# One block for u and v, later loads of x, turns by TensorE and banks by age in a fused decoder layer on eight cores

### What is the reference?

```python
D_MODEL = 1024; SEQ = 2048; D_A = D_B = 512; D_FF = 4096; CHUNK = 128
mod = silu(c) @ w_ada + b_ada
sh1, sc1, gt1, sh2, sc2, gt2 = split(mod, 6)
h = rmsnorm(x, g_mix) * (1.0 + sc1) + sh1
u, v, bg, cg, hin = split(h @ w_in, [512, 1024, 1536, 2048])
u = gelu(u)
v = rmsnorm(gelu(v).reshape(..., 8, 64), g_v)
a_out = u * chunk_spatial_mix(v, w_s, b_s)
y_conv, new_conv = short_conv(cg * hin, conv_prev, w_conv)
x = x + gt1 * (concatenate([a_out, bg * y_conv]) @ w_out)
h2 = rmsnorm(x, g_ffn) * (1.0 + sc2) + sh2
x = x + gt2 * (square(relu(h2 @ w_ff1)) @ w_ff2)
y = rmsnorm(x, g_final)
```

### Which lines change?

The weights of u and v become one block in SBUF, loaded in two halves of k with DRAM rows of 4 KB; the loads of x for tiles 1 and 2 wait for later transfers; TensorE takes u and v of tile 0 by these halves, and u of tile 1 whole. The banks of the first tiles are dealt out anew, and three rings of banks are turned instead of being set. The turns of tiles 2 to 7 of the second stage go from the DMA to TensorE, between the two halves of ff2 of the tile before. The orders of some ScalarE, VectorE and GpSimd steps change with it. For the last half tile the product with the final gain is made ahead of the row's statistic, and the last scaling is shared by VectorE and ScalarE and stored by one transfer.

```diff
+    def turn_to(self, first, without=None):
+        n = self.i % len(self.ring)
+        self.ring, self.i = first + [b for b in self.ring[n:] + self.ring[:n] if b != without], 0
...
-XT_BANKS = (5, 6, 7, 2)
-U_BANKS = ((3, 4), (0, 1), (3, 4))
-V_BANKS = ((2, 5), (6, 7), (3, 4))
+XT_BANKS = (5, 6, 5, 6)
+U_BANKS = (3, 4)
+V_BANKS = ((2, 7), (5, 6), (3, 4))
...
-BY_DMA = tuple(range(2, NT))
...
+        def v_part(i, j, hf):
+            if hf == 0:
+                home["v", i, j], before = banks.fixed(V_BANKS[i][j], vg_done, (i, j))
+                pe.wait_ge(*before)
+            pe.wait_ge(uv_in[hf], 0)
+            for n in (2 * hf, 2 * hf + 1):
+                pe.wait_ge(hT_dve if n % 2 else hT_act, ("x", i, n))
+            for k in range(4 * hf, 4 * hf + 4):
+                eng.matmul(home["v", i, j], lhsT=a_h3(i)[:, k, rows(j)], rhs=win["v"][:, k, :], start=(k == 0), stop=False)
...
+        first_transposes(0, 0)
         ada_cols(2)
-        first_transposes(0, 0)
+        first_transposes(0, 1)
         u_part(0, 0)
-        first_transposes(0, 1)
+        v_part(0, 0, 0)
+        v_part(0, 1, 0)
         ada_cols(3)
-        first_transposes(1, 0)
-        u_part(0, 1)
-        first_transposes(1, 1)
-        u_part(1, 0)
-        u_part(1, 1)
         spread_cols(2)
         spread_cols(3)
-        v_open(0, 0)
-        v_open(0, 1)
-        spatial_setup()
+        u_part(0, 1)
+        first_transposes(1, 0)
+        v_part(0, 0, 1)
+        v_part(0, 1, 1)
+        first_transposes(1, 1)
+        u_whole(1)
+        v_open(1, 0)
+        v_open(1, 1)
         a_transposes(2, 0)
         a_transposes(2, 1)
-        v_open(1, 0)
-        v_open(1, 1)
+        u_whole(2)
         ada_cols(0)
+        spatial_setup()
         first_weights()
-        u_whole(2)
         ada_cols(1)
...
-        banks.ring, banks.i = [0, 1, 2, 3, 4, 5, 6], 0
+        banks.turn_to([], 7)
         ada_cols(5)
         for i in range(3, NT):
+            if i == 5:
+                banks.turn_to([7])
             v(i, 0)
...
         for i in range(NT):
+            if i == 1:
+                banks.turn_to([], 7)
             for f in range(32):
                 ff1(i, f)
...
             elif i < NT - 1:
                 ff2(i, 0, 0, 0, 512)
                 ff2(i, 0, 1, 512, 512)
+                b_transposes(i + 1, 0)
+                b_transposes(i + 1, 1)
                 ff2(i, 1, 0, 0, 512)
                 ff2(i, 1, 1, 512, 512)
...
+            else:
+                c_of(7, 2)
+                c_of(7, 3)
+                tap0(7, 2)
                 b_h_out(0, 0)
                 b_h_out(0, 1)
+                tap0(7, 3)
...
             elif i < NT - 1:
+                b_h_out(i + 1, 0)
+                b_h_out(i + 1, 1)
                 y_squares(i, 0)
                 y_squares(i, 1)
...
+                if (i, f) == (1, 0):
+                    y_out_of(0, 0, 0)
+                    y_out_of(0, 0, 1)
+                    y_out_of(0, 1, 0)
+                if (i, f) == (1, 1):
+                    y_out_of(0, 1, 1)
...
             elif i < NT - 1:
+                b_normed(i + 1, 0)
+                b_normed(i + 1, 1)
                 y_out_of(i, 0, 0)
-                b_normed(i + 1, 0)
                 y_out_of(i, 0, 1)
-                b_normed(i + 1, 1)
...
                 y_added(7, 1, 0, 0, 512, ("x2", 7, 0, 1))
+                last_weighted(0, 0, 512)
                 y_added(7, 1, 1, 512, 256, ("x2", 7, 1, 0))
+                last_weighted(1, 512, 256)
                 last_sum(1, 1)
+                last_mean()
                 y_added(7, 1, 2, 768, 256, ("x2", 7, 1, 1))
-                last_sum(1, 2)
-                last_scaled(1, 2)
+                last_weighted(2, 768, 256)
+                last_root_times()
...
-        def load_u(hf):
+        def load_uv(hf):
             ks = slice(4 * hf, 4 * hf + 4)
-            eng.dma_start(out=win["u"][:, ks, :], in_=win_src[:, ks, 0:512]).then_inc(*win_in["u hi" if hf else "u"].up(0, 16))
+            eng.dma_start(out=win_uv[:, ks, :], in_=win_src[:, ks, 0:1024]).then_inc(*uv_in[hf].up(0, 16))
...
-        load_u(0)
+        load_uv(0)
         ada(3)
-        load_u(1)
+        load_uv(1)
...
-        load_win("v")
         ada(0)
...
-            if i in (1, 2):
-                sp.wait_ge(ada_in[i - 1], i + 1)
+            if i == 1:
+                sp.wait_ge(ada_in[1], 3)
+            elif i == 2:
+                sp.wait_ge(uv_in[1], 0)
...
-        def turn(i, j):
-            sp.wait_ge(hb_done, ("B", i, j))
-            sp.wait_ge(ps_f1, (i - 2, 31))
-            eng.dma_start_transpose(out=b_h3(i)[:, :, rows(j)], in_=hb[j]).then_inc(*turned_in[j].up(i, 16))
...
-            if i + 1 in BY_DMA:
-                turn(i + 1, 0)
-                turn(i + 1, 1)
```

More of the change, by code:

```diff
@@ L80, in take @@
         return self.fixed(b, flag, key)
-WIN_COLS = {"u": 0, "v": 512, "B": 1024, "C": 1536, "h": 2048}
+WIN_COLS = {"B": 1024, "C": 1536, "h": 2048}
 BA_COL = {"u": 0, "C": 4, "h": 8, "B": 12}
@@ L151, in many @@
         return [t for t, _ in made], made[0][1]
-    win = {nm: take("win_" + nm, 4096, BF16)[0].rearrange("p (k n) -> p k n", k=8) for nm in "uvBCh"}
+    win_uv = take("win_uv", 8192, BF16)[0].rearrange("p (k n) -> p k n", k=8)
+    win = {nm: take("win_" + nm, 4096, BF16)[0].rearrange("p (k n) -> p k n", k=8) for nm in "BCh"}
+    win["u"], win["v"] = win_uv[:, :, 0:512], win_uv[:, :, 512:1024]
     wout, wout_off = take("wout", 8 * D, BF16)
@@ L324, in write_program @@
     ada_in = [flag("ada_in%d" % s) for s in range(3)]
-    win_in = {nm: flag("win_in_" + nm) for nm in "uvBCh"}
-    win_in["u hi"] = flag("win_in_u_hi")
+    win_in = {nm: flag("win_in_" + nm) for nm in "BCh"}
+    uv_in = [flag("uv_in%d" % hf) for hf in range(2)]
     wout_in = [flag("wout_in%d" % n) for n in range(2)]
@@ L337, in write_program @@
     small_out = flag("small_out")
-    turned_in = [flag("turned_in%d" % j) for j in range(2)]
     hist_out = flag("hist_out")
@@ L355, in write_program @@
     a_done, wo_done, row_done, s_done = flag("a_done"), flag("wo_done"), flag("row_done"), flag("s_done")
+    yw_done, ylast_done = flag("yw_done"), flag("ylast_done")
     bF_done, f_done, ty_done, y_done = flag("bF_done"), flag("f_done"), flag("ty_done"), flag("y_done")
@@ L443, in h_landed, with weights_landed @@
                 pe.wait_ge(s_done, "h1")
+        def weights_landed(nm):
+            if nm in "uv":
+                for hf in range(2):
+                    pe.wait_ge(uv_in[hf], 0)
+            else:
+                pe.wait_ge(win_in[nm], 0)
         def projection(ps, i, nm, c, o=0):
             h, w = a_h3(i), a_w(i)
-            pe.wait_ge(win_in[nm], 0)
-            if nm == "u":
-                pe.wait_ge(win_in["u hi"], 0)
+            weights_landed(nm)
             h_landed(i)
@@ L459, in u_part @@
                     if o == 0:
-                        pair, before = banks.fixed(U_BANKS[i][c // 2], ur_done, (i, c // 2))
+                        pair, before = banks.fixed(U_BANKS[c // 2], ur_done, (i, c // 2))
                         pe.wait_ge(*before)
@@ L490, in v_open @@
             pe.wait_ge(*before)
-            pe.wait_ge(win_in["v"], 0)
+            weights_landed("v")
             h_landed(i)
@@ L595, in spatial_setup @@
             for half in range(2):
-                ps, before = banks.fixed(3 + half, wmT_done, half)
+                ps, before = banks.take(wmT_done, half)
                 home["wst", half] = ps
@@ L738, in ff1 @@
             pe.wait_ge(ff1_in[p], 0)
[L739 to L743, removed]
+            pe.wait_ge(hT_act, ("B", i, 1))
             if i == 0:
@@ L819, in tensor_program @@
         bias_cols("C")
-        banks.ring, banks.i = [2, 5, 0, 6, 1, 7], 0
+        banks.ring, banks.i = [2, 7, 0, 5, 1, 6], 0
         for c in range(4):
@@ L828, in tensor_program @@
         c_of(1, 3)
-        banks.ring, banks.i = [3, 4, 1, 7, 2, 5, 0, 6], 0
+        banks.ring, banks.i = [3, 4, 1, 6, 2, 7, 0, 5], 0
         bias_cols("h")
@@ L933, in b_squares @@
                 act.wait_ge(x_in[b_x(i) + j], ("B", i))
[L934 to L937, removed]
+            act.wait_ge(ps_tr, ("B", i - 1, j) if i else ("A", 7, j))
             eng.activation(out=hb[j], in_=X[b_x(i) + j], func=AF.Square, accum_out=b_stat(i, j)[0]).then_inc(*sq_done.up(("B", i, j)))
@@ L954, in u_raw @@
             act.wait_ge(ps_u, (i, 2 * half + 1))
-            eng.activation(out=ur[i][:, half * 512:half * 512 + 512], in_=psum[U_BANKS[i][half]], func=AF.Copy).then_inc(*ur_done.up((i, half)))
+            eng.activation(out=ur[i][:, half * 512:half * 512 + 512], in_=psum[U_BANKS[half]], func=AF.Copy).then_inc(*ur_done.up((i, half)))
         def spread_rows(q):
@@ L1089, in scalar_program @@
         first_h(0, 0)
+        first_h(0, 1)
+        spread_rows(2)
+        spread_rows(3)
         a_squares(1, 0)
+        scale_x(1, 0)
         a_squares(1, 1)
```

(72 more changed lines are left out.)

### What did one profiled run look like?

One profiled execution on the slowest core, in us unless ns is written; L12 is line 12 of the kernel. 1 busy time (PEld: TensorE's weight loads), 2 busy tenths in 40 slices (PEclk: granted clock), 3 DMA queues, 4 the chain that ended last, 5 costly groups with the idle time before them and its releaser, 6 DMA issues.

```text
span 757.6 us, 15962 instructions; the slowest of 8 cores (754.3 to 757.6 us)
## 1 busy us (share of the span) xinstructions
PE 718.8 (95%) x5775; PEld 495.4 (65%) x5775; DVE 371.1 (49%) x801; ACT 267.8 (35%) x573; POOL 150.8 (20%) x159
## 2 busy tenths in 40 slices
PE   2789987999999999999999999999999999999996
PEld 2556775757576676845964864865865855855854
DVE  0315886676766665523443543533533533534523
ACT  4434543424243342522440540530531521521611
POOL 5123534553636344010020000000000000000000
PEclk9899999999999999999999999999999999999998
DMA  9999979999799469940301201201201211201001
GB/s 151 206 186 155 213 134 160 180 219 169 166 158 167 100 106 154 167 78 1 113 2 55 89 1 55 85 1 57 84 15 43 84 9 48 84 16 43 29 1 57
DMA packets 55010, 72.76 MB, mean 96 GB/s; under 512 B 14468, under 2 KB 42886, under 8 KB 54934
## 3 DMA queue, kind: packets, MB, share of 16 engines
q0 software_dynamic: 32320, 36.70, 34.5%
q1 hardware_dynamic: 22614, 35.04, 14.9%
HBM read 90.46 MB, written 14.86 MB: 139 GB/s over the span
## 4 chain that ended last, share of the span: by engine, by line
PE 85%; DMA 5%; DVE 5%; issue 3%; POOL 1%; ACT 1%; DVEq 0%; POOLq 0%; ACTq 0%
PE ps L747 30%; PE ps L755 26%; PE ps L452 9%; PE ps L590 7%; DMA win_v<-w_in 5%; PE ps L779 4%; PE ps L514 2%; DVE acc L1202 2%; PE ps L494 2%; PE ps L390 1%; PE ps L692 1%; PE ps L423 1%; POOL stat L1825 0%; DVE stat L1279 0%; DVE z L1202 0%
## 5 line engine op out<-in xcount | busy, mean ns | idle before, releaser
L747 PE MATMUL ps<-hT,wff 128*128 128x256 bf16 (+1 forms) x2048 | 230.4, 275 | 3.0 <-DVE tmpy L1199 1.7
L747 PEld LDWEIGHTS ps<-hT,wff 128*128 128x128 bf16 x2048 | 200.5, 98 | 31.8 <-issue 3.8
L755 PE MATMUL ps<-wff,f1T 128*128 128x512 bf16 (+1 forms) x928 | 194.6, 372 | 0.0
L1825 POOL TENSOR_TENSOR stat<-stat,mhalf 128x1 f32<-128x1 f32 (+1 forms) x64 | 59.1, 925 | 525.5 <-DVE stat L1205 525.3
L755 PEld LDWEIGHTS ps<-wff,f1T 128*128 128x128 bf16 x928 | 90.8, 98 | 101.4
L1057 ACT ACTIVATE rr<-ps,bF 128x256 f32<-128x256 f32 x256 | 117.5, 473 | 111.9 <-PE ps L747 64.8
L1199 DVE TENSOR_TENSOR f1T<-rr 128x256 bf16<-128x256 f32 x256 | 106.6, 425 | 78.6 <-ACT rr L1057 77.8
L1199 DVE TENSOR_TENSOR tmpy<-ps,gt1B 128x512 f32<-128x512 f32 (+1 forms) x33 | 22.3, 675 | 129.3 <-PE ps L755 109.5
L1068 ACT ACTIVATE tmpA<-X 128x1024 f32<-128x1024 f32 x14 | 14.8, 1058 | 153.5 <-DVE X L1199 153.5
L1853 POOL TENSOR_TENSOR X<-tmpx,X 128x512 f32<-128x512 f32 x32 | 42.0, 1320 | 25.0 <-DVE tmpx L1199 25.0
L1202 DVE SCALAR_TENSOR_TENSOR hb<-X,stat,g1B 128x1024 bf16<-128x1024 f32 x28 | 37.5, 1351 | 1.6 <-POOL stat L1825 1.6
(11 more groups left out here) (207 smaller groups left out, 652.2 us busy)
## 6 DMA issues: line engine op xcount, KB each, us to landing
wff<-w_ff POOLq DMA_DIRECT2D x16, 1024.0 KB, 21.2
ada<-w_ada POOLq DMA_DIRECT2D x12, 1024.0 KB, 24.2
X<-x_p SPq DMA_DIRECT2D x16, 512.0 KB, 9.1
y_p<-X SPq DMA_DIRECT2D x14, 512.0 KB, 2.8
x_scr<-X SPq DMA_DIRECT2D x12, 512.0 KB, 6.9
X<-x_scr SPq DMA_DIRECT2D x12, 512.0 KB, 3.8
wout<-w_out POOLq DMA_DIRECT2D x2, 1024.0 KB, 14.1
win_u<-w_in POOLq DMA_DIRECT2D x2, 512.0 KB, 21.1
```

The costliest lines, as they stand in the source:

```text
L747: ins = eng.matmul(ps[:, 0:w], lhsT=wff1[p][:, k, o:o + 128], rhs=h[:, k, 0:w], start=(k == 0), stop=(k == 7))
L755: ins = eng.matmul(ps[:, 0:w], lhsT=f1T[:, k, rows(j)], rhs=wff2[:, k, lo:lo + w], start=(k == 0), stop=(k == 31))
L1825: return eng.tensor_tensor(out=out, in0=in_, in1=mhalf[:, 0:n], op=ALU.pow)
```

### What were the times without the change?

| | |
|---|---|
| median of 3 runs | 759.17 us (758.6 to 759.17) |
| the profiled execution | 759.46 us |
| its span on the slowest core | 757.6 us (cores 754.3 to 757.6) |
| TensorE busy, share of the span | 718.8 us, 95% |
| VectorE, ScalarE, GpSimd busy | 371.1, 267.8, 150.8 us |
| TensorE busy in 0 to 60 us | 38.71 us |
| TensorE busy in 340 to 740 us | 398.27 us |
| last matmul ends, span ends | 750.57 us, 757.6 us |

### What did the forecast say?

After about 60 us TensorE, 95% busy, was taken to bound the kernel, transfers ahead of that. Terms -2 - 6 + 6.6 - 0.5 made about -2 us: 757.2 us, range 752.5 to 762.

### Did it help?

Slower: a run takes 1.0% more time than it did.

The changed kernel takes 767.57 us (median of 5 runs), against 759.17 us before, measured side by side: the ratio is 1.0103, with a 95% interval of 1.009 to 1.0116. It is slower by 1%, about 7.8 us.

A forecast was written before the change was run, and what follows sets the result against it.

The forecast's parts named there:

- the start, to the bias of u: Loading stage: u and v together in halves, the second landing some 6 us sooner; 2 us gained.
- waits for banks and evacuations: Middle: waits of 4.2, 2.3, 1.7 and 1.3 us; banks ordered by age and earlier draining gain 6 us.
- turns of tiles 2 to 7 by TensorE in place of the DMA: Feed-forward: sixteen TensorE turns per tile cost 1.1 us, six tiles add 6.6 us, and nothing is bought back.
- the end: Kernel's end: the last row sum and half of the last scaling leave the chain, about 0.5 us gained.
- some 6 us sooner: Start: estimated earlier landing of the second half of u and v, against v's 45.14 us, from bytes left in front.
- most of tile 1, u and turns included, moves behind that landing: Start: work the old order did while waiting for v now follows the second half's landing; no separate size given.
- strongest case for the other side: Late x cancels the start's gain, the 4.2 us wait moves, turns cost whole: about 762 us; chance of slower 0.24.

### Why was the prediction wrong?

The prediction was 757.2 us, 2 us faster; the kernel came out at 767.57 us against 759.17 us. Its sum had four terms (the start ends at the first product for u's bias column; the times measured are of the median one of the eight cores):

| term | predicted, us | measured, us |
|---|---|---|
| the start, to the bias of u | -2 | +8.6 |
| waits for banks and evacuations | -6 | -6.2 (the stretch from the start to ff1 -4.5, waits at tile edges of ff1 -1.7) |
| turns of tiles 2 to 7 by TensorE in place of the DMA | +6.6 | +5.3 |
| the end | -0.5 | -0.4 |

The measured terms are stretches of the median core and waits from the two traces, and sum to +7.3 us; the span of the median core grew by 7.2 us. One term failed, and it alone made the outcome. Without the start the prediction sums to +0.1 us, and with the old start and all the rest of the change the kernel took 760.42 us, a ratio of 1.0002 (0.999 to 1.0014) to the kernel before.

**The main cause is the joining of u and v in one block of weights.** With that joining alone put into the old start, the kernel took 768.34 us and the ratio to the kernel before went from 1.0002 to 1.0092 (1.0074 to 1.011), which is 0.90% of 759.8 us, or 6.8 us. The joining alone brought u's bias column to 75.6 us on the median core, from 67.4 us with the old start; the whole changed start brought it to 75.2 us. Before, u came first: its second half was there at 32.1 us, and from 29 to 45 us TensorE was busy for 12.83 of 16 us, 9.8 us of them with the turns of tile 1 and u of tiles 0 and 1, until v landed at 44.8 us. The wait for v was only 2.1 us, so there was little for an earlier v to win. With the block, u's second half comes only when as much of v has come too. In the old order it landed at 41.6 us, TensorE waited 13.7 us for the two halves, and was busy for 6.28 of those 16 us. Two things were not run: the block taken out of the changed start, and v moved ahead of u's second half by separate loads. So it stays open whether the cost is of the joining itself or of moving half of v ahead of u's second half, which comes with it.

**The late loads of x do not mend it, they move it.** The change holds x of tile 1 back until the second ada block (the second 512 columns of the modulation weights to be loaded) has landed, and x of tile 2 until the second half of u and v has. That brings this half forward to 37.02 us (with both loads of x released as before it landed at 40.15 us), but x of tile 1 then lands at 39.9 us instead of 27.0. TensorE stood 4.8 us for it with v of tile 0 ready behind, and was busy for 6.87 of the 16 us. That the two loads trade places agrees with what the Trainium skill says in "DMA: Bandwidth & Descriptors", section "Issuing engines are not separate DMA queues": transfers started by different engines interleave on the same 16 DMA engines. The traces agree: here the loads of x, started by SyncE, held up that half of u and v, started by GpSimd, by 3.1 us.

**So the step that failed was the start's gain of 2 us, read from the landing and not from the work in front of it.** The prediction compared the new landing with that of v alone and put u's later one at nothing. It saw that the second half would land "some 6 us sooner" than v had. That was right, and more: 37.0 against 44.8 us. It also said that "most of tile 1, u and turns included, moves behind that landing, and that is work the old order did while it waited". Then it counted a gain of 2 us without costing that sentence. The rows of the kernel before had the price: from 30.45 to 40.25 us TensorE had 9.8 us of turns and u almost without a gap. After the change the second half of u's weights landed 4.9 us later on the median core, and tile 1's turn began 13.9 us later on the slowest (44.35 against 30.45 us). Its strongest case for the other side let the start gain nothing and did not let it lose; by its own terms (the start 0, the waits -1.8 as 4.2 of the 6 us only move, the turns +6.6, the end -0.5) that case comes to 763.5 us, above the 762 us that it named and that ended the range.

**None of the repairs, all with the block kept, gave it back.** The changed kernel's ratio is 1.0103 (1.009 to 1.0116). Releasing x early alone gave nothing (1.0173, 1.0095 to 1.0251): ScalarE took tile 1's squares only at 39.3 us, behind work on the second ada block. Placing those statistics early as well gave 1.0076 (1.0053 to 1.0099). Leaving x late and running v of tile 0 ahead of tile 1's turns gave 1.0072 (1.0046 to 1.0099). Putting tile 1's turns and half its v ahead of the second half of the weights, on top of the early x and statistics, gave 1.0051 (1.0034 to 1.0068): the second ada block then landed at 33.2 us, 4.3 us later than before, with a whole megabyte of u and v in front of it and x beside it; TensorE's order has tile 1's turns behind that block's product, and half of tile 1's features are scaled by it. The changed order also has TensorE wait for the evacuations of its own results (1.94, 1.05 and 1.73 us in the trace after), with no other work put between. How much of the 8.6 us these would cost under the old loads was not run by itself.

**The turns were rightly seen as a pure cost, a little oversized.** With the turns of tiles 2 to 7 given back to the DMA and all else changed, the ratio fell from 1.0103 (1.009 to 1.0116) to 1.0031 (1.002 to 1.0043), 5.5 us. The prediction took 1.1 us for the sixteen of a tile, the busy time of the group, which runs to the end of the last turn; the next product starts 0.89 us after the first turn.

**The waits were sized right in sum on the median core, not one by one.** Of TensorE's four waits behind the start, those of 4.2, 1.7 and 1.3 us went and that of 2.3 us stayed, as 2.4 us. Two new ones of 1.5 us appeared: one in which the engine waited for nothing that the profile shows, and one for a later block of the modulation weights. These rows are of the slowest cores, where the stretch from u's bias column to ff1 shrank only from 216.9 to 216.1 us, against 4.5 us on the median core. So part of the agreement in size is luck, and the time, which is the slowest core's, shows no gain from the rest of the change (1.0002).

### What carries over to other kernels?

While weights are landing, price a change of the load order by what the busiest engine has to do between landings, not by when the last landing is. Here the transfer that was brought forward had been waited for by 2.1 us, so it could give no more than that, and what was joined in front of it cost 6.8 us. Before joining two loads, look for the work that runs on the first alone. The chain of waits named the load of v alone; the row of TensorE's busy time in that stretch (12.83 of 16 us) told how much work hung on the load of u.

### What did the runs show of the hardware?

A TensorE turn (128x128, bf16) is listed as 219 ns long, but sixteen of them follow each other in 0.89 us, 56 ns each, so a group's mean is no price. The page "TensorE: Matmul & The Clock Gate" of the Trainium skill, section "PE-mode transpose", gives about 275 ns for one such turn in a kernel. The 219 ns listed here are nearer to it than the 56 ns; for a run of turns the measured spacing decides.

The eight cores of one execution can differ by more than a change is worth: with the old start and the rest of the change spans ran from 749.9 us (granted clock 0.992) to 760.4 us (0.983), where the kernel before had 754.3 to 757.6 us. All of this spread arose before ff1, which the two cores reached at 275.9 and 286.4 us; from there both took 467.3 us to the last product. The median core got 1.0 us faster and the time, which is the slowest core's, did not.
